# In_proj on tokens that already carry the norm's factor, all six weight slabs of a group as high and low float32r halves

## The diff under test

The tokens get the norm's factor before in_proj: all eight tiles of x are loaded first, squared on ScalarE and summed by eight matmuls with a matrix of ones; after the root, VectorE scales each tile, ScalarE copies the high half and VectorE takes the low half. The multiplications with the factor on each slab's result go. Now the convolution reads x and B straight from PSUM. C and z slabs are split in halves too: a matmul of the high weights with the high and low tokens side by side (388 or 396 columns), and one of the low weights with the high tokens; the two parts of the result are put together by a ScalarE copy and a VectorE addition. The ring of halves holds five slabs instead of four. The state of the scan is formed with one multiplication less.

```diff
@@ -22,7 +22,8 @@
 CH = 64
 RING = 8
 MORE = 14
-HALVES = 4
+HALVES = 5
+SPLIT = 6
 EARLY = 4
 
 
...
@@ -55,10 +56,10 @@
 TG, GW, GO = 3, 24, 22
 ROUNDS = TG * CT1 // 4 + 1
 NW = 2 * GO + GW
-SUM_STEP = 8
 FIRST_BANKS = (2, 0, 1, 7, 4, 5)
-
-WARM = (9, 10, 4, 8, 2, 10)
+BANKS = (2, 0, 2, 1, 0, 1)
+
+WARM = (6, 10, 4, 8, 2, 12)
 LATE = 4
 Q_ORDER = (0, 4, 1, 2, 3, 5, 6, 7)
 SCORE_BANKS = ((7, 0), (1, 4), (7, 0), (1, 4))
...
@@ -107,7 +108,7 @@
 
 def split_order(n):
 
-    return n // GROUP_SLABS * 3 + n % GROUP_SLABS if n < N_IN and n % GROUP_SLABS < 3 else None
+    return n if n < N_IN else None
 
 
 class Core:
...
@@ -299,16 +301,17 @@
         return pe.matmul(ps[:, bank, :], wl, k.hs[:, c, 0, :], start=False, stop=(c == KT - 1))
 
     def window(n, c, bank):
-        if n < GROUP_SLABS and n % GROUP_SLABS == 3:
-            pe.wait_ge(k.window_done, c + 1)
-        src = k.hw[:, c, :] if n % GROUP_SLABS == 3 else k.hw[:, c, HALO:]
-        return pe.matmul(ps[:, bank, 0:src.shape[1]], weights(n, c), src, start=(c == 0), stop=(c == KT - 1))
+
+        w0 = WC0 if n % GROUP_SLABS == 3 else W0
+        wh, wl = parts(n, c)
+        pe.matmul(ps[:, bank, 0:2 * (SEQ - w0)], wh, k.hs[:, c, :, w0:SEQ], start=(c == 0), stop=False, skip_group_check=True)
+        return pe.matmul(ps[:, bank, 0:SEQ - w0], wl, k.hs[:, c, 0, w0:SEQ], start=False, stop=(c == KT - 1), skip_group_check=True)
 
     def slab_ready(n):
         if split_order(n) is not None:
             pe.wait_ge(*k.lo_ready(n))
         elif n in HALVED:
-            pe.wait_ge(k.lo_dve, 3 * NG + HALVED.index(n) + 1)
+            pe.wait_ge(k.lo_dve, SPLIT * NG + HALVED.index(n) + 1)
         else:
             place, _, held = PLACES[n]
             pe.wait_ge(k.raw_loaded[place], 16 * held)
...
@@ -361,7 +364,7 @@
         pe.wait_ge(k.xbc_done, g * 4 + 2)
         if g == 0:
             pe.wait_ge(k.z_scaled, 2)
-            pe.wait_ge(k.xbc_scaled, 4)
+            pe.wait_ge(k.c_summed, 1)
         else:
             pe.wait_ge(k.y_done, g * 2)
         for j in range(2):
@@ -386,8 +389,8 @@
         pe.wait_ge(k.xtok_done, g * 4 + 4)
         pe.wait_ge(k.cbm_done, g + 1)
         for c in range(3):
-            out = ps[:, 4, c * 256:(c + 1) * 256] if c < 2 else ps[:, 3, 0:256]
-            last = pe.matmul(out, k.btok[:, c, :], k.xdd[:, c, :], start=True, stop=True)
+            half = slice(256, 512) if c == 2 else slice(0, 256)
+            last = pe.matmul(ps[:, 4, half], k.btok[:, c, :], k.xdd[:, c, :], start=(c != 1), stop=(c != 0))
         last.then_inc(k.state_ready, 1)
 
     def ssd_3(g):
@@ -427,15 +430,19 @@
             if n < GROUP_SLABS:
                 slab(n, FIRST_BANKS[n], window)
                 continue
-            if G == 1 and j < 5:
-                pe.wait_ge(k.xbc_scaled, j - 1)
-            elif j < 3:
-                pe.wait_ge(k.xbc_scaled, G * 4 + j - 2)
-            elif j < 5:
...
-                pe.wait_ge(k.z_scaled, G * 2 + j - 4)
+            if j == 0:
+                pe.wait_ge(k.conv_done, 4 * g + 2)
+            elif j == 1:
+                pe.wait_ge(k.c_summed, G)
+            elif j == 2:
+                pe.wait_ge(k.conv_done, 4 * g + (1 if G == 1 else 3))
+            elif j == 4:
+                pe.wait_ge(k.conv_done, 4 * G + 1)
+            elif G == 1:
+                pe.wait_ge(k.conv_done, 2 if j == 3 else 3)
             else:
-                pe.wait_ge(k.xbc_scaled, G * 4 + 1)
...
@@ -458,15 +465,15 @@
             pe.matmul(ps[0:NH, 3, :], k.wdt_hi[:, w], k.hs[:, step, 0, :], start=(step == 0), stop=False)
             pe.matmul(ps[0:NH, 3, :], k.wdt_hi[:, w], k.hs[:, step, 1, :], start=False, stop=False)
             last = pe.matmul(ps[0:NH, 3, :], k.wdt_lo[:, w], k.hs[:, step, 0, :], start=False, stop=(step == KT - 1))
-        if step == 0:
-            keep_clock(WARM[5])
         if step == KT - 1:
             last.then_inc(k.dt_ready, 1)
-        if step == SUM_STEP:
-            pe.wait_ge(k.sq_added, KT)
-            pe.matmul(ps[:, 6, :], k.ones[:, :], k.acc[:, :], start=True, stop=True).then_inc(k.sums_ready, 1)
 
     keep_clock(WARM[0])
+    for c in range(KT):
+        pe.wait_ge(k.sq_done, c + 1)
+        last = pe.matmul(ps[:, 6, :], k.ones[:, :], k.sq[c % 2][:, :], start=(c == 0), stop=(c == KT - 1))
+        last.then_inc(k.sq_added if c < KT - 1 else k.sums_ready, 1)
+    keep_clock(WARM[5])
     first_slabs([(j, FIRST_BANKS[j], full) for j in range(3)], k.lo_part_done, 0, with_first_slabs, 2, 1)
     slab(3, FIRST_BANKS[3], window)
     for G in range(1, NG + 1):
...
@@ -790,9 +797,9 @@
 
     def high(G, j):
 
-        n, i = G * GROUP_SLABS + j, 3 * G + j
+        n, i = G * GROUP_SLABS + j, SPLIT * G + j
         if i >= HALVES:
-            act.wait_ge(k.slab_used, (i - HALVES) // 3 * GROUP_SLABS + (i - HALVES) % 3 + 1)
+            act.wait_ge(k.slab_used, i - HALVES + 1)
         place, _, held = PLACES[n]
         act.wait_ge(k.raw_loaded[place], 16 * held)
         act.activation(k.whi[i % HALVES][:, :], k.raw[place], ACT.Copy).then_inc(k.hi_act, 1)
...
@@ -811,30 +818,27 @@
 
     act.preload_act_table_set(EXP_SET)
     act.wait_ge(k.eps_set, 1)
-    act.wait_ge(k.scales_loaded, 16)
     for c in range(KT):
         act.wait_ge(k.x_loaded[c], 16)
-        act.activation(k.hs[:, c, 0, :], k.h[:, c, :], ACT.Copy, scale=col(k, "a_pre", c)).then_inc(k.hi_part_done, 1)
-        if c == 0:
-            act.wait_ge(k.wdt_loaded, 16)
-            act.activation(k.wdt_hi[:, :], k.wdt[:, :], ACT.Copy).then_inc(k.wdt_hi_done, 1)
+        x_squares(c)
+    act.wait_ge(k.wdt_loaded, 16)
+    act.activation(k.wdt_hi[:, :], k.wdt[:, :], ACT.Copy).then_inc(k.wdt_hi_done, 1)
+    act.wait_ge(k.sums_ready, 1)
+    rsqrt(k.rpre[:, :], ps[:, 6, :]).then_inc(k.rstd_done, 1)
+    for c in range(KT):
+        act.wait_ge(k.x_scaled, c + 1)
+        act.activation(k.hs[:, c, 0, :], k.xs[c % 4][:, :], ACT.Copy).then_inc(k.hi_part_done, 1)
         if c in (0, 2, 4):
             high(0, c // 2)
-        if c >= 4:
-            x_squares(c - 4)
-    for c in range(KT - 4, KT):
-        x_squares(c)
-    high(1, 0)
-    high(1, 1)
+    for j in range(2):
+        high(0, 3 + j)
     act.wait_ge(k.par_loaded, 16)
     act.wait_ge(k.small_loaded, 16 * 4)
-    act.wait_ge(k.sums_ready, 1)
-    rsqrt(k.rpre[:, :], ps[:, 6, :]).then_inc(k.rstd_done, 1)
 
     def softplus_steps():
         tap0(0, 0)
-        act.wait_ge(k.dt_scaled, 1)
-        own.link(act.activation(k.dtx[:, :], k.dta[:, :], ACT.Identity, bias=k.hpar[:, 0:1]))
+        act.wait_ge(k.dt_ready, 1)
+        own.link(act.activation(k.dtx[:, :], ps[0:NH, 3, :], ACT.Identity, bias=k.hpar[:, 0:1]))
         own.link(act.activation(k.dta[:, :], k.dtx[:, :], ACT.Abs))
         act.activation(k.dte[:, :], k.dta[:, :], ACT.Exp, scale=-1.0).then_inc(k.dt_exp, 1)
         act.activation(k.aneg[:, :], k.hpar[:, 1:2], ACT.Exp).then_inc(k.dt_exp, 1)
...
@@ -860,8 +865,12 @@
         tile = (G * 2, G * 2 + 1, G + 16, G + 24)[i]
         if G or i >= 2:
             act.wait_ge(k.xbc_done, G * 4 + i - 1)
-        act.wait_ge(k.xbc_scaled, G * 4 + i + 1)
-        src, dst = (k.xbc[1][:, HALO:NC_], k.cacc[1][:, 0:NU]) if i == 3 else (k.xbc[i % 2][:, :], k.cacc[i % 2][:, :])
+        if i == 3:
+            act.wait_ge(k.c_summed, G + 1)
+            src, dst = k.xbc[1][:, HALO:NC_], k.cacc[1][:, 0:NU]
+        else:
+            act.wait_ge(k.slab_used, G * GROUP_SLABS + i + 1)
+            src, dst = ps[:, bank_of(G, i), :], k.cacc[i % 2][:, :]
         act.activation(dst, src, ACT.Identity, bias=col(k, "a_convb", tile), scale=col(k, "a_conv", 3 * 32 + tile)).then_inc(k.tap0_done, 1)
 
     def conv_silu(G, i):
@@ -896,6 +905,18 @@
             m = k.csb[g % 2][:, 2 * j:2 * j + 2, CW:NCS]
             act.activation(m, m, ACT.Exp, scale=-1.0).then_inc(k.l_done, 1)
 
+    def c_low(G):
+        act.wait_ge(k.slab_used, G * GROUP_SLABS + 4)
+        if G:
+            act.wait_ge(k.c_summed, G)
+        act.activation(k.clow[:, :], ps[:, bank_of(G, 3), NC_:2 * NC_], ACT.Copy).then_inc(k.c_copied, 1)
+
+    def z_low(g, j):
+        act.wait_ge(k.slab_used, g * GROUP_SLABS + 5 + j)
+        if g:
+            act.wait_ge(k.z_scaled, 2 * g)
+        act.activation(k.zlow[:, j, :], ps[:, bank_of(g, 4 + j), NU:2 * NU], ACT.Copy).then_inc(k.z_copied, 1)
+
     def b_tokens(g):
         act.wait_ge(k.btok_ready, g + 1)
         if g:
...
@@ -933,6 +954,8 @@
         conv_silu(g, 3)
         if g:
             b_tokens(g)
+        for j in range(2):
+            z_low(g, j)
         for j in range(2):
             act.wait_ge(k.z_scaled, g * 2 + j + 1)
             act.activation(k.sz[:, j, :], k.sz[:, j, :], ACT.Silu).then_inc(k.z_done, 1)
...
@@ -944,8 +967,9 @@
             load_cs(1)
             b_tokens(0)
             tap0(1, 0)
+            high(1, 2)
             tap0(1, 1)
-            high(2, 0)
+            high(1, 3)
             exps(0)
```

(197 more changed lines are left out.)

## What the kernel has to compute

```python
def rmsnorm(x, w):
    y = x * lax.rsqrt(jnp.mean(x * x, axis=-1, keepdims=True) + EPS)
    return y * w

def mamba2_mixer(h, in_proj, conv_w, conv_b, dt_bias, a_log, ...):   # h = rmsnorm(x, a_norm_pre)
    z, xbc, dt_raw = jnp.split(h @ in_proj, [D_INNER, D_INNER + D_CONV_CH], axis=-1)
    xbc = silu(causal_dwconv(xbc, conv_w, conv_b))          # 4 taps along the tokens
    xs, bm, cm = jnp.split(xbc, ...)                        # x: 2048, B: 8 x 128, C: 8 x 128
    dt = softplus(dt_raw + dt_bias)
    y = ssd_scan(xs, dt, -exp(a_log), bm, cm) + xs * d_skip # 8 groups of 4 heads
    yg = y * silu(z)                                        # then a norm per group, and out_proj
```

## The kernel as it stood

| what | us |
| --- | --- |
| median of 3 runs (lowest, highest) | 649.84 (629.79, 649.93) |
| the profiled execution: its own time | 628.49 |
| span of its slowest core (all cores: 624.0 to 626.3) | 626.3 |
| TensorE busy in the span (97%) | 604.7 |
| VectorE busy (67%) | 417.8 |
| ScalarE busy (54%) | 338.8 |
| between 85 and 260 us (175 us): TensorE, VectorE, ScalarE busy | 173.47, 130.91, 98.53 |
| gate sums' matmul (`ssd_5`) of two groups in a row starts at | 136.45, 166.63 |

### Profiler output for the unedited kernel

How to read it: one execution, slowest core, us unless ns; L and a number is a source line. 1 busy time by engine, 2 the same in 40 slices (tenths; PEclk the granted TensorE clock), 3 DMA queues, 4 the chain that set the end, 5 groups by cost and what they waited for, 6 DMA issues and landing times.

```text
span 626.2 us, 10571 instructions; the slowest of 8 cores (624.0 to 626.3 us)
## 1 busy us (share of the span) xinstructions
PE 604.7 (97%) x3963; PEld 508.8 (81%) x3963; DVE 417.8 (67%) x882; ACT 338.8 (54%) x706; POOL 11.6 (2%) x26
## 2 busy tenths in 40 slices
PE   7999799999999999999999999999999999999995
PEld 6798779897979798989999999999999988333341
DVE  4787868686868777575568899999656462134352
ACT  4674773738374755544666666668547251133341
POOL 0000000000000000000020000000003000000000
PEclk9999989999999999999999999999999999999998
DMA  8834343433335351589948576677870944899992
GB/s 240 297 142 132 108 128 97 141 105 131 108 129 129 107 182 54 140 253 335 355 162 261 182 246 219 209 241 246 259 230 18 272 132 141 276 285 329 343 323 68
DMA packets 37803, 121.43 MB, mean 194 GB/s; under 512 B 4408, under 2 KB 8698, under 8 KB 37754
## 3 DMA queue, kind: packets, MB, share of 16 engines
q1 hardware_dynamic: 33482, 116.50, 58.4%
q10 hardware_dynamic: 4272, 4.28, 2.7%
HBM read 120.43 MB, written 0.33 MB: 193 GB/s over the span
## 4 chain that ended last, share of the span: by engine, by line
PE 71%; DVE 15%; ACT 8%; issue 5%; DMA 1%; DVEq 0%; ACTq 0%; SPq 0%
PE ps L305 9%; PE ps L730 9%; PE ps L320 9%; PE ps L299 5%; PE ps L297 5%; PE ps L298 5%; PE ps L321 4%; DVE cv L1517 3%; DVE fwlo L275 3%; PE ps L561 3%; PE ps L754 3%; PE ps L669 2%; PE ps L597 2%; PE ps L590 2%; PE ps L408 1%
## 5 line engine op out<-in xcount | busy, mean ns | idle before, releaser
L297 PE MATMUL ps<-hs,whi 128*128 128x512 f32 x192 | 78.4, 408 | 0.0
L299 PE MATMUL ps<-hs,wlo 128*128 128x512 f32 x192 | 75.6, 394 | 0.0
L298 PE MATMUL ps<-hs,whi 128*128 128x512 f32 x192 | 75.4, 393 | 0.0
L320 PE MATMUL ps<-hs0h,fwhi 128*128 128x388 f32 x232 | 69.0, 366 | 0.6 <-DVE fwlo L275 0.6
L1245 DVE SCALAR_TENSOR_TENSOR cacc<-xbc,par,cacc 128x511 f32<-128x511 f32 (+3 forms) x96 | 63.8, 666 | 6.1 <-ACT cacc L865 3.8
L305 PE MATMUL ps<-hw,raw 128*128 128x194 f32 (+1 forms) x384 | 66.2, 328 | 0.0
L305 PEld LDWEIGHTS ps<-hw,raw 128*128 128x128 f32 x384 | 64.1, 189 | 0.6
L321 PE MATMUL ps<-hs0h,fwlo 128*128 128x194 f32 x232 | 58.5, 252 | 0.0
L275 DVE TENSOR_TENSOR fwlo<-more,fwhi 128x1024 fp32r<-128x1024 f32 x39 | 47.1, 1221 | 16.6 <-ACT fwhi L269 16.6
L320 PE MATMUL ps<-fh,fwhi 128*128 128x384 f32 x176 | 50.8, 361 | 0.8 <-DVE fwlo L275 0.5
L269 ACT ACTIVATE fwhi<-more 128x1024 fp32r<-128x1024 f32 x39 | 41.1, 1053 | 18.8 <-PE ps L321 18.8
(11 more groups left out here) (245 smaller groups left out, 1189.4 us busy)
## 6 DMA issues: line engine op xcount, KB each, us to landing
raw<-in_slabs SPq DMA_DIRECT2D x112, 512.0 KB, 6.3
more<-in_slabs SPq DMA_DIRECT2D x104, 512.0 KB, 7.2
csb<-cs_scratch ACTq DMA_DIRECT2D x8, 514.0 KB, 5.0
h<-in_x SPq DMA_DIRECT2D x8, 256.0 KB, 8.4
par<-in_par SPq DMA_DIRECT2D x1, 306.0 KB, 10.3
rows<-in_rows SPq DMA_DIRECT2D x1, 256.0 KB, 3.7
out<-down SPq DMA_DIRECT2D x2, 128.0 KB, 2.3
wdt<-in_wdt SPq DMA_DIRECT2D x1, 128.0 KB, 4.6
```

What stands on the lines that cost most here:

```text
L297: pe.matmul(ps[:, bank, :], wh, k.hs[:, c, 0, :], start=(c == 0), stop=False)
L298: pe.matmul(ps[:, bank, :], wh, k.hs[:, c, 1, :], start=False, stop=False)
L299: return pe.matmul(ps[:, bank, :], wl, k.hs[:, c, 0, :], start=False, stop=(c == KT - 1))
L320: pe.matmul(ps[:, bank, 0:2 * width], k.fwhi[i][:, w], halves, start=start, stop=False, skip_group_check=True)
```

## Timing with the edit

Run time went up by 6.0%.

| | before | changed |
| --- | --- | --- |
| median of all runs | 640.34 us | 668.44 us |
| lowest run | 629.79 us | 667.46 us |
| ratio, undisturbed runs (95% interval) | 1 | 1.060 (1.0569 to 1.0631) |
| profiled execution | 628.49 us | 667.46 us |
| span of its slowest core | 626.3 us | 665.7 us |

The change makes the kernel 6.0% slower. Two of the four runs of the kernel before (649.84 and 649.93 us) and one of the changed kernel (693.16 us) are disturbed executions, which stand in the medians and which the ratio leaves out.

What follows compares the result with a forecast made beforehand. TensorE is nearly full in in_proj, but a loop through the state and VectorE's work to the C sum was taken to set each group: 628.5 + 23 (six groups) + 3 (start) = 654 us, range 637 to 666.

Steps and rivals of the forecast that it cites:

- TensorE's gain: In in_proj groups, high and low row pairs start every 0.29 us against 0.33 in float32, saving about 0.9 us a group.
- The six middle groups: Six in_proj groups with a loop of 34.4 us against 30.2 cost some 23 us, less where norm halves are absent.
- a loop of 34.4 us: Per group: z1's end to the state 18.0 us, VectorE's work until C is summed 14.1, then z1 2.3.
- The state 2.5 us later: Three highs before tap 0 add 2.1 us, z copies and sums 1.1; two state steps and a scaling go.
- The start: Before in_proj: dt waits until near 16 us, first slabs end some 6 us later, first-group idle time returns part: +3 us.
- The way to the other side: Added work hides in VectorE's idle quarter, state no later, 5 us lost at start: 626 us; chance within 2%: 0.18.

## Review

### Why the prediction was right in its direction and wrong in its size

**Main cause.** The change takes 38.8 us more (629.6 to 668.4) chiefly because the added high and low halves, and in the second group the convolution that now holds a PSUM bank, stand in the fixed orders of ScalarE and VectorE where TensorE's next work hangs on the instructions behind them. Moving a few instructions of these two engines, and leaving no work out, brought the kernel to 641.3 us: 27.1 of the 38.8 us. With the C and z slabs in float32 again, three slabs a group split and the norm kept ahead of in_proj it took 644.1 us, so 24.3 us come with the three added slabs. The 11.7 us that the new order does not give back are near to what the norm's start costs: with the root, squares and sums left out the changed kernel took 657.6 us, 10.8 less.

**The direction was right, the size was not.** The forecast was 654 us and slower by over 2%; measured were 668.4 us, above the range that was given (637 to 666).

**TensorE's gain was sized rightly.** A high and low row pair of a z slab was taken to start every 0.29 us against 0.33 in float32, about 0.9 us a group, and does (48.29 to 48.58). In the reordered kernel of 641.3 us the C and z0 slabs take 4.70 us against 5.32 before, and the z1 slab 2.41 against 2.63: 0.84 us. Yet a group takes 30.1 us there against 30.2, since z1 starts 0.85 us behind the gate sums' matmul and not 0.33, and the transposes and scores behind z1 take 1.96 us and not 1.56.

**The six middle groups: the mechanism was right, the size too large.** The forecast was a loop of 34.4 us against 30.2 (from the end of z1 through the state and the C sum to z1 again), with the state late because tap 0 stands behind three highs, and the C sum late behind the low halves: 23 us in all. The six groups grew by 14.2 us; only two of them took what the loop says (33.7 and 34.2 us), the first took 37.4 and the other three 30.4 to 31.0. Both waits were sized too large. The state 2.5 us later, on top of the 0.50 us of before, made a wait of 3.0 us, and 1.6 to 2.1 were measured. What was left of the loop (4.2 us longer, plus the 0.9 gained, less 2.5) gave the C sum 2.6 us a group, and it made TensorE wait in every other group only, 3.04, 0.92, 1.44 and then 0.37 us. The 3.04 us are hardly the added halves' work: the kernel with C and z in float32 again waits 3.0 us there too. With tap 0 ahead of two of the three highs the kernel took 658.9 us and the wait for the state fell from 11.9 to 3.3 us in all; with the second group reordered as well and the C sum moved ahead of one low half, six groups took 182.7 us instead of 197.6. So both links were the ones named.

**The start: this is the step that failed.** The forecast had the first slabs 6 us late and let idle time in the first group give 3 of them back. They were 10.0 us late (the first C slab started at 44.77 us against 34.74): the first dt matmul came at 19.78 and not near 16, behind squares that waited for x and for TensorE's sums, and VectorE's scaling and halving. And nothing was given back; the delay grew to 24.8 us at the first gate sum. The sum had no term for the second group's own order. There the low half of its second slab stands behind the decay steps, and TensorE stood still for 3.8 us. The convolution that frees the bank for its third slab, and behind it that slab's low half, stand behind the token columns, which wait for TensorE itself; there it stood still for 6.15 us, of which the low half by itself is some 1.2: the kernel with C and z in float32 again waits 4.9 us for that convolution. With those halves, tap 0 and the convolution moved ahead, and the decay steps untouched, the kernel took 658.5 us and the waits for low halves in that stretch were 0.5 us and less.

**The clock was not in the sum.** Behind these two waits TensorE ran at 1.2 GHz (granted 0.67 between 60 and 85 us), and a slab of three matmuls a row block took 8.4 us instead of 5.5, twice: some 6 us, as much again as the longer wait. With the halves and the convolution moved ahead the stretch was at 1.00. The clock fell in three of the six middle groups too (granted 0.86, 0.95 and 0.95); in the second of these such a slab took 7.15 us instead of 5.55.

**The way to the other side** was that the added work hides in VectorE's idle quarter. As the kernel stands it does not. In a different order nearly all of it does: with the added halves still made six groups took 182.7 us, as good as the 182.8 with C and z unsplit. The idle quarter is real; the order withheld it.

### What to carry to other kernels

When engines run fixed orders, price an added instruction by its place: follow the chain from the last thing TensorE gave to the next it waits for, and see whether the addition stands in it. Do this for the first rounds of a loop separately, since their setup work shares the same queues; here 24.8 of 39.4 us were lost before the first gate sum, 10 of them by the start itself. Work whose result is needed late (a weight slab's half) goes behind whatever frees a PSUM bank or feeds the next matmul.

### What the runs showed that had not been expected

- Two waits of the same length did not have the same effect on the clock. In the changed kernel the wait of 2.11 us at 186.66 us was followed by a stretch at 1.2 GHz (row blocks 1.28 us apart at 188.67 and 189.95), with a wait of 0.92 us at the z1 slab earlier in that group. The next group had a wait of 2.1 us and no other, and a granted clock of 1.00 throughout. So the groups alternate, 33.7 and 31.0 us, then 34.2 and 31.0: a likely reason, which no run shows by itself, is that the slow group delays TensorE so much that the C sum is in time for the next.
- The convolution's taps 1 to 3 on VectorE cost the same from PSUM as from SBUF: 747 ns against 746 for 128 x 511 in float32. Tap 0 on ScalarE took 760 ns from PSUM and 810 from SBUF. The Trainium skill (VectorE: DVE Perf Modes, "Why PSUM operands drop a tier") has VectorE at its basic rate for float32 when an operand lies in PSUM. By the two figures above this instruction lost no speed here by the operand in PSUM; no run shows which rate it had. The price of reading from PSUM was another: the bank stays taken until the third tap, and with C and z in float32 again TensorE waited 4.9 us for it in the second group.
